# Gate rank projection over four column groups, its expansion over two row groups, bias in the exponential

### What does this kernel compute?

```python
h = _rmsnorm(x, g_mix)
u, q, k, v, og, zr, ga, gb = jnp.split(h @ w_in, IN_SPLIT_IDX, axis=-1)
...
loga = jax.nn.log_sigmoid((zr @ w_gk_up + b_gk).astype(f32)) / GLA_TAU   # w_gk_up: 16 x 256
...
b = jnp.cumsum(gc, axis=2)          # inclusive log-decay, gc is a chunk of loga
qe = qc * jnp.exp(b)
ke = kc * jnp.exp(-b)
```

### What was edited?

The weight of the rank projection is padded from 16 to 32 columns for each K tile. Its output goes to four groups of 32 partitions of one PSUM bank; groups 0 and 2 sum the K tiles 0 to 3, groups 1 and 3 the K tiles 4 to 7. Each half sum is thus computed twice, and sixteen matmuls stand where eight did. The copy to `zrT` takes all 128 partitions. The expansion's weight stands four times, 32 rows each (16 of them zero); output half c contracts the partitions 64c to 64c+63, which adds the two half sums. The bias leaves the matmul and becomes the (negated) bias of the exponential; it is loaded at the start and negated once on VectorE.

```diff
-                pe(mmK(b, 16, n, lambda k: wzv[:, k, :], lambda k: hT[:, k, c0:c0 + n], 8),
-                   [wz[:, :], hT[:, :, c0:c0 + n]], [banks[b][:, :]])
-                cpy(zrT[0:16, 0:n], banks[b][0:16, 0:n])
+                fns = []
+                for kk in range(4):
+                    for g in range(4):
+                        k = kk + 4 * (g % 2)
+                        fns.append(lambda e, k=k, g=g, kk=kk: e.matmul(banks[b][32 * g:32 * g + 32, 0:n], lhsT=wzv[:, k, :],
+                                                                      rhs=hT[:, k, c0:c0 + n], start=(kk == 0), stop=(kk == 3)))
+                pe(fns, [wz[:, :], hT[:, :, c0:c0 + n]], [banks[b][:, :]])
+                cpy(zrT[:, 0:n], banks[b][:, 0:n])
 
             def gk():
-                outs = []
+                outs, fns = [], []
                 for c in range(2):
-                    b = nbank()
-                    out = banks[b][:, 0:n]
-                    pe([lambda e, c=c, out=out: e.matmul(out, lhsT=wgk_s[:, c * 128:(c + 1) * 128], rhs=zrT[0:17, 0:n],
-                                                         start=True, stop=True)],
-                       [wgk_s[:, :], zrT[0:17, 0:n]], [out])
+                    out = banks[nbank()][:, 0:n]
+                    fns.append(lambda e, c=c, out=out: e.matmul(out, lhsT=wgk_s[64 * c:64 * c + 64, :], rhs=zrT[64 * c:64 * c + 64, 0:n],
+                                                                start=True, stop=True))
                     outs.append((out, nsgt()[:, 0:n]))
-                for out, sg in outs:
-                    act(sg, out, AF.Exp, scale=-1.0)
+                pe(fns, [wgk_s[:, :], zrT[:, 0:n]], [o for o, _ in outs])
+                for c, (out, sg) in enumerate(outs):
+                    act(sg, out, AF.Exp, scale=-1.0, bias=bgk[:, 2 + c:3 + c])
                 for out, sg in outs:
                     act(sg, sg, AF.Ln, bias=1.0)
                 for c, (out, sg) in enumerate(outs):
```

The tiles and the start:

```diff
-    wz = sb("wz", [128, 128], BF16)
+    wz = sb("wz", [128, 256], BF16)
...
-    wgk_s = sb("wgk_s", [17, 256])
+    wgk_s = sb("wgk_s", [128, 128])
+    bgk = sb("bgk", [128, 4])
...
-    zrT = sb("zrT", [17, 512])
+    zrT = sb("zrT", [128, 512])
...
+    T.dma('act', 'd_bgk', [(bgk[:, 0:2], b_gk[:, :])], writes=[bgk[:, 0:2]])
...
-    mset(zrT[:, :], 1.0)
+    T.op('dve', lambda e: e.tensor_scalar(out=bgk[:, 2:4], in0=bgk[:, 0:2], scalar1=-1.0, scalar2=None, op0=ALU.mult),
+         reads=[bgk[:, 0:2]], writes=[bgk[:, 2:4]])
...
+    wgk2 = np.zeros((2, 2, 32, 128), np.float32)
+    wgk2[:, :, 0:16] = f(w_gk_up)[0].reshape(16, 2, 128).transpose(1, 0, 2)[:, None]
+    wgk2 = wgk2.reshape(128, 128)
+    wz2 = np.zeros((128, 8, 32), np.float32)
+    wz2[:, :, 0:16] = tile_k(w_in[:, 2048:2064]).reshape(128, 8, 16)
+    wz2 = wz2.reshape(128, 256)
```

More of the change, by code:

```diff
@@ L229, in build_program @@
     g_mix = din("g_mix", [1, D]); g_ffn = din("g_ffn", [1, D]); g_fin = din("g_final", [1, D])
-    g_gn = din("g_gla_norm", [1, 128]); w_gk = din("w_gk", [17, 256])
+    g_gn = din("g_gla_norm", [1, 128]); w_gk = din("w_gk", [128, 128]); b_gk = din("b_gk", [128, 2])
     w_pg = din("w_pool_group", [128, 512]); pscale = din("pool_scale", [128, 4])
-    w_z = din("w_z", [128, 128])
+    w_z = din("w_z", [128, 256])
     w_a = din("w_a", [12, 128, 4096])
@@ L1218 @@
         "g_gla_norm": f(g_gla_norm).reshape(1, 128),
-        "w_gk": np.concatenate([f(w_gk_up)[0], f(b_gk).reshape(1, 256)], 0),
+        "w_gk": wgk2, "b_gk": np.ascontiguousarray(f(b_gk).reshape(2, 128).T),
         "w_pool_group": np.ascontiguousarray(f(w_pool_group)[0].transpose(1, 0, 2)).reshape(128, 512),
         "pool_scale": np.ascontiguousarray(f(pool_scale).reshape(4, 128).T),
-        "w_z": tile_k(w_in[:, 2048:2064]), "w_a": w_a, "w_f": np.stack(fl, 0), "w_f2": np.stack(f2, 0),
+        "w_z": wz2, "w_a": w_a, "w_f": np.stack(fl, 0), "w_f2": np.stack(f2, 0),
         "consts": _CONSTS[0], "wsd": _CONSTS[1],
```

### Where does the old version spend its time?

How to read it: one execution, slowest core, us unless ns; L and a number is a source line. 1 busy time by engine, 2 the same in 40 slices (tenths; PEclk the granted TensorE clock), 3 DMA queues, 4 the chain that set the end, 5 groups by cost and what they waited for, 6 DMA issues and landing times.

```text
span 928.0 us, 14428 instructions; the slowest of 8 cores (922.9 to 928.0 us)
## 1 busy us (share of the span) xinstructions
PE 889.3 (96%) x4864; PEld 454.8 (49%) x4864; DVE 442.0 (48%) x725; ACT 257.2 (28%) x504; POOL 111.2 (12%) x217
## 2 busy tenths in 40 slices
PE   0998999999999999999999999999999999999996
PEld 0544456665555466546654444444444444444442
DVE  3576655656633522342246665656562331242236
ACT  1635153322322212202224442332231101101122
POOL 6300011201200000100112100120120000000002
PEclk9999999999999999999999999999999999999999
DMA  8964574456773956463876897336575662372503
GB/s 176 238 127 82 78 108 69 65 108 120 136 112 60 182 112 97 87 136 69 124 103 182 174 239 122 46 54 85 89 128 97 98 118 39 59 131 46 91 24 159
DMA packets 57657, 101.29 MB, mean 109 GB/s; under 512 B 42089, under 2 KB 42618, under 8 KB 50274
## 3 DMA queue, kind: packets, MB, share of 16 engines
q0 software_dynamic: 10560, 67.55, 43.6%
q1 hardware_dynamic: 46576, 32.68, 14.5%
q10 hardware_dynamic: 450, 0.15, 0.3%
HBM read 140.57 MB, written 11.40 MB: 164 GB/s over the span
## 4 chain that ended last, share of the span: by engine, by line
PE 92%; DMA 4%; issue 1%; DVE 1%; ACT 1%; POOL 0%; DVEq 0%; ACTq 0%; POOLq 0%
PE ps L447 87%; DMA xres<-xp 2%; DMA ring<-w_f 1%; DMA ring<-w_a 1%; PE ps L551 1%; DVE R L344 1%; PE ps L755 1%; ACT R L338 0%; PE ps L736 0%; PE ps L432 0%; PE ps L719 0%; PE ps L756 0%; PE ps L1004 0%; PE ps L635 0%; POOL xres L205 0%
## 5 line engine op out<-in xcount | busy, mean ns | idle before, releaser
L447 PE MATMUL ps<-hT,ring 128*128 128x512 bf16 (+3 forms) x2728 | 512.4, 345 | 1.7 <-DMA ring<-w_f 1.0
L447 PEld LDWEIGHTS ps<-hT,ring 128*128 128x128 bf16 x2728 | 262.1, 98 | 233.1 <-issue 6.0
L338 ACT ACTIVATE sgt<-ps 128x512 f32<-128x512 f32 (+3 forms) x217 | 115.1, 532 | 447.2 <-PE ps L447 391.3
L447 PE MATMUL ps<-ring,R 128*128 128x512 bf16 (+1 forms) x1020 | 222.5, 379 | 0.0
L344 DVE TENSOR_TENSOR R<-ps,sgt 128x384 bf16<-128x384 f32 (+2 forms) x110 | 66.5, 605 | 239.0 <-PE ps L447 231.6
L447 PEld LDWEIGHTS ps<-ring,R 128*128 128x128 bf16 (+1 forms) x1020 | 100.8, 99 | 118.6 <-issue 1.2
L344 DVE TENSOR_TENSOR xres<-xres,ps 128x512 f32<-128x512 f32 (+1 forms) x102 | 69.7, 686 | 66.2 <-PE ps L447 65.9
L340 ACT ACTIVATE R<-xres 128x1024 bf16<-128x1024 f32 (+2 forms) x44 | 45.6, 1037 | 99.4 <-DVE xres L348 43.4
L447 PE MATMUL ps<-R,ring 128*128 128x384 bf16 (+2 forms) x320 | 71.0, 344 | 0.0
L447 PE MATMUL ps<-ring,hT 128*128 128x512 bf16 (+1 forms) x280 | 66.0, 391 | 4.7 <-ACT hT L338 4.7
L205 POOL DMA_DIRECT2D ring<-w_f x34 | 18.7, 550 | 293.9 <-PE ps L447 292.6
(11 more groups left out here) (102 smaller groups left out, 433.1 us busy)
## 6 DMA issues: line engine op xcount, KB each, us to landing
ring<-w_f POOLq DMA_DIRECT2D x30, 1024.0 KB, 12.1
ring<-w_a POOLq DMA_DIRECT2D x24, 1024.0 KB, 11.9
y_p<-xres SPq DMA_DIRECT2D x15, 512.0 KB, 2.7
xres<-xp POOLq DMA_DIRECT2D x8, 512.0 KB, 19.9
R<-xp SPq DMA_DIRECT2D x8, 512.0 KB, 6.7
xres<-xp SPq DMA_DIRECT2D x8, 512.0 KB, 23.2
ring<-w_f POOLq DMA_DIRECT2D x4, 768.0 KB, 12.2
R<-sgla SPq DMA_DIRECT2D x2, 1024.0 KB, 11.0
```

The source lines that it names most:

```text
L338: T.op('act', lambda e: e.activation(out=out, in_=in_, func=func, scale=scale, bias=bias), reads=rd, writes=wr)
L447: return [(lambda e, k=k: e.matmul(out, lhsT=lw(k), rhs=rx(k), start=(k == 0), stop=(k == K - 1))) for k in range(K)]
```

### What were the times without the change?

| | |
|---|---|
| time, median of 3 runs | 930.46 us (929.46 to 930.49) |
| profiled execution | 929.21 us, its span 928.0 us on the slowest core |
| spans of the cores | 922.9 to 928.0 us |
| TensorE matmuls (PE) | 889.3 us busy, 96% of the span, 4864 |
| TensorE weight loads (PEld) | 454.8 us, 49% |
| VectorE (DVE) | 442.0 us, 48% |
| ScalarE (ACT) | 257.2 us, 28% |
| GpSimd (POOL) | 111.2 us, 12% |
| granted TensorE clock, slowest core | 0.996 of full |

### What was predicted before the run?

TensorE was taken as the bound, with 92% of the chain that ended last; four full blocks save 4 x (0.78 + 0.48) = 5.0 us, less 0.4 us for row-group drains: 4.6 us less, 925.9 us, range 922.3 to 929.8.

### Faster or slower?

About level: a run takes 0.32% less time than it did.

The changed kernel takes 926.70 us against 929.69 us before; the ratio is 0.9968 with a 95% interval of 0.9955 to 0.9980. That is 3.0 us less (1.9 to 4.2), where 4.6 us were forecast; the forecast of 925.9 us started from the 930.46 us of three runs. The profiled execution took 927.21 us, its span was 926.1 us on the slowest core, and the spans of the eight cores are 919.6 to 926.1 us.

The account below looks back on a forecast made before the run.

Parts of the forecast that it names:

- Do parts of the array run at once?: Sample state update: eight matmuls into two column halves took 0.34 us, not 0.46, so column groups overlap, with some drain.
- The projection saves 0.78 us a block: Rank projection, each full block: sixteen matmuls in four overlapping rounds take 1.05 us instead of 1.83, saving 0.78 us.
- The drain: End of the split rank projection: about 0.13 us on top of four rounds of 0.23 us.
- The expansion saves 0.48 us a block: Expansion, each full block: with issue in order only the middle two of four records overlap, saving 0.48 us of 1.91.
- A microsecond taken from the two products is a microsecond off the end: Projection and expansion follow dense matmuls without a gap, so all TensorE time saved there should come off the end.
- The copy keeps its time: Copy to zrT between the two products: same time, since it moves the same 512 columns over more partitions.
- The change removes no other work: Outside the two products nothing is saved; the new bias load and negation fall where VectorE waits for the first activations.

Follow-up runs that it names:

- The trace with the 4.7 us wait: The changed kernel with block A's two scans moved behind block B's copy to zrT on VectorE, first pass only: 927.45 us, ratio 0.9988.

### Why was the prediction right, and where its sum was wrong?

**The cause of the measured outcome.** The change takes 0.85 us of TensorE from each of the two products in each of four full blocks, about 7 us (4 x 1.70, and 0.3 for the sample block: 0.44 to 0.29 and 0.58 to 0.39), and 3.0 us (1.9 to 4.2) of that reach the end. The rest is given back where TensorE isn't what sets the pace.

In the first pass, the stretch from the sample block's projection to the matmuls that read `sqb` (the pool expansion) is set by a chain that alternates between VectorE and ScalarE, with TensorE's expansion in it: copy to `zrT`, expansion, exponential, logarithm, scan, exponentials, copy to `sqb`. Without its waits TensorE has 19.5 us of work in the stretch before (23.3 less 1.25, 0.82 and 1.75) and 15.9 us after (22.0 less 1.42, 2.72 and 1.97), 3.6 us less, but the stretch shrinks only from 23.3 to 22.0 us. On three cores, those with the longest spans, it is 22.9 us: the half clock falls on block B's expansion there, which holds TensorE 2.01 us instead of 1.06 and delays the chain. On two more it falls on part of it (1.60 and 1.31 us) and the stretch is 22.5 and 22.2 us, longer by just what the expansion is. Where it falls on the dense matmuls behind that, or behind the stretch, the stretch is 22.0 us all the same.

In the second pass block A's 1.70 us count in full, and of block B's 1.70 us, 0.71 us turn into a wait for the copy to `zrT` (0.9 to 1.0 us are left). As an estimate that makes 1.3 + 1.7 + 0.9 = 3.9 us, and 3.0 us on the cores where the half clock falls on that expansion. It leaves out the half clock behind the stretch, which two cores had before and one after, 1.7 us each.

What shows that the chain sets the stretch: with the place of one pair of scans and one copy changed, and TensorE's instructions as they were, it fell to 19.3 us on all eight cores, the clock stayed full there, and the kernel took 922.15 us, 0.9932 of before. This does not show what the split is worth by itself with the waits shortened, since the same moves in the kernel before weren't run; that kernel's stretch could not be under its 19.5 us of TensorE work.

**Do parts of the array run at once? Right.** The prediction read this from the sample state update, where eight matmuls into two column halves held TensorE 0.34 us instead of 0.46. Sixteen matmuls over four column groups hold it 0.98 us; one after another at 1.83/8 us they would need 3.66 us. The Trainium skill, "TensorE: Matmul & The Clock Gate", Part 3, has 2.38 times for three column groups and 3.07 times for four row groups of 512 columns; these runs have 3.66 / 0.98 = 3.7 times for four column groups, so more than the page's figures, which are of other packings.

**The projection saves 0.78 us a block: right in size.** It saves 0.85 us. The drain was guessed at 0.13 us; 0.98 - 4 x 0.23 leaves 0.06 us.

**The expansion saves 0.48 us a block: mis-sized, it saves 0.85 us.** The step was that its four records come as two for one row group and then two for the other, so that only the middle two overlap. The records show two pairs. TensorE instructions of the expansion in the changed kernel, core 5 (median duration in the middle, first and last start), first of a window of 0.1 us at its start and then of the whole:

```profile
L558 PE MATMUL ps<-zrT,wgk_s x2: 664/678/693, 528.6 to 528.6; 64*128 64x512 f32 x2
...
L558 PE MATMUL ps<-zrT,wgk_s x4: 589/626/693, 528.6 to 529.1; 64*128 64x512 f32 x4
```

Two records began together at 528.6 us and the last at 529.1 us, and the four hold TensorE 1.06 us, about the time of two (0.96 us) and not of three (1.43 us): so the two row groups run side by side in both halves. With the expansion split alone the kernel took 926.69 us (0.9972 of before), the time of the whole change.

**A microsecond taken from the two products is a microsecond off the end: wrong.** This was the step that failed. It rested on TensorE's 92% of the whole chain and on one place where both products follow dense matmuls without a gap, block B of the second pass. In the first pass of the kernel before, TensorE already waited 1.25 us for `zrT`, 0.82 us for ScalarE and, on the three cores without half clock in the stretch, 1.75 us for `sqb`; the eight cores' equal stretch (23.27 to 23.32 us) said that TensorE didn't set it. With the projection split alone, 3.4 us of TensorE work went and the kernel took 928.21 us, a ratio of 0.9994 (0.9984 to 1.0004). Since the expansion split alone gave 0.9972 (0.9960 to 0.9984) and both gave 0.9968, no gain from splitting the projection is seen either way.

**The copy keeps its time: right, and beside the point.** It takes 0.68 us in both kernels. What matters is when it starts, and it stands in VectorE's queue behind the pooling windows and the scans. In the second pass, before, VectorE was through with the windows and waited 0.60 us for the projection, and the copy ended at 526.89 us, 0.97 us ahead of its reader. After, VectorE's last window operation starts 2.04 us behind the projection's start instead of 0.70 us (core 5), because TensorE arrives earlier, by block A's 0.85 us of expansion, and VectorE doesn't: from the start of block A's expansion to that operation the work on ScalarE, GpSimd and VectorE that leads to it takes 29.10 us after and 28.62 us before. So the windows end after the projection, and TensorE waits 0.71 us.

**The change removes no other work: it adds some.** The new bias load and its negation are hidden at the start, as the prediction had it (on core 5 VectorE's first normalization starts 0.27 us later, its second not later). But with the bias tile as an operand each exponential of 512 columns takes 0.68 us instead of 0.58, and these stand on the chain that sets the first pass. ScalarE on core 3 from 55 to 82 us, before and then after:

```profile
L338 ACT ACTIVATE sgt<-ps 128x512 f32<-128x512 f32 x4 | 2.2, 583 | 0.0
```

```profile
L339 ACT ACTIVATE sgt<-ps,bgk 128x512 f32<-128x512 f32 x4 | 2.5, 677 | 0.2 <-PE ps L558 0.2
```

No run separates what this costs at the end; the busy time of these exponentials grows by 0.3 us here, and that of the sample block's pair from 0.37 to 0.56 us.

The two main errors, the size of the saving and how much of it counts, went opposite ways. TensorE saved 7 us instead of 4.6 us, and less than half of that was kept. That the forecast came within 1 us of the measured time is in part luck.

### What carries over to other kernels?

When a product is made shorter, look at what runs between it and its reader: the copy is as long as before and stands where the queue of its engine puts it, and if that engine's other work doesn't get shorter too, the copy comes late. Before counting a saving, take the stretch and see whether TensorE sets it: a wait of TensorE somewhere in it, or a length that is equal on all cores though their clocks are not, means that another chain does. Taking away one wait is then no test of a cause, since the next wait may take over all of it (here one wait fell from 2.7 to 0.5 us and the next grew from 2.0 to 4.7 us). And to know what a change is worth once the waits are moved, the same moves must be run without the change, which is missing here.

### What did the runs show of the hardware?

The half clock came where TensorE waits, but the length of the waits doesn't tell when. With a wait of 4.7 us for `sqb` the granted clock was 0.50 (1.2 GHz) in the matmuls behind it on all eight cores, and eight dense matmuls of 512 columns took 3.42 us instead of 1.73. In the changed kernel each core lost 1.7 us of full clock in the same region (50 to 95 us), and none did where both orders were changed. Where only the expansion was split, two cores in eight lost it, though TensorE waited more (1.47, 1.84 and 1.97 us) than in the kernel before (1.25, 0.82 and up to 1.75 us), where seven did. The Trainium skill, "TensorE: Matmul & The Clock Gate", Why this matters for your kernels, advises against idle gaps of TensorE between bursts of matmuls. The trace with the 4.7 us wait agrees; what brought the episodes of the kernel before, behind shorter waits, stays open.

A change of the array's shape costs about 0.1 us. The same eight projection matmuls took 1.83 us into 16 output rows and 1.73 us into 128, where neighbours have the full shape too, and the eight dense matmuls ahead of them 1.82 and 1.73 us; the expansion took 1.91 us with 17 rows of the array and 1.72 us with all 128 (second pass, block A), but 1.89 us with all 128 where the projection into groups of 32 rows follows it. The Trainium skill, "TensorEngine Tiling (Array Packing)", Tiling Modes, says that a change of mode drains TensorE; the trace agrees, with about 0.1 us for each change and 0.2 us for going in and out.

An exponential of 512 columns on ScalarE that reads its bias from a tile took 0.68 us, one without it 0.58 us (mean of four each, first pass).
